# Moving the gate units of a gated-recurrence mixer ahead of its attention, and its gate arithmetic beside the attention

## The chip, the cores and the metric

The kernel runs on one core of a Trainium2 chip. The metric is the device time of one launch in microseconds (us); lower is better. Engines are named as the profile names them: PE is TensorE, DVE is VectorE, ACT is ScalarE, SP issues the weight transfers. Each engine works through its own list of instructions in order and stops at a semaphore wait until another engine has raised that semaphore.

## The reference, cut to what matters

The program is four transformer layers and then one diffusion-style block, all in float32. The change is in the mixer of that last block, which takes 256 latent tokens and 256 context tokens, 1024 features each:

```python
cq, ckv, kpe, hq, hi, hg, ff, fb = split(h @ w_in)      # h_lat and h_ctx
# attention group: 4 heads, 256 queries, 512 keys
q = rmsnorm(cq) @ w_uq;  k, v = rmsnorm(ckv) @ w_ukv    # rotary part from kpe and q
o_mla = softmax(q k^T) v                                 # in blocks of 128 queries
# recurrent group: 4 heads, forward with ff, backward with fb
f = lb + (1 - lb) * sigmoid(ff);  k = 1 - f;  g = log f
b = cumsum(g) in chunks of 64
A = mask((q exp(b - b_mid)) (k exp(b_mid - b))^T)
o = (q exp(b)) S + A v;  S = exp(b_end) S + (k exp(b_end - b))^T v   # S starts from the context
out = concat(o_mla, rmsnorm(o) * silu(hg)) @ w_out
```

## The kernel before, in words

All weights come as one stream of 1 MB units, [128, 2048] float32, through a ring of three buffers (`raw`). For a unit that is multiplied in full precision, ACT first writes its rounded upper part (`split_hi`, L344) and DVE the remainder (`split_lo`, L806); PE then makes each product of three matmuls (`product`, L1508 to L1510). The rings of the two parts also hold three units, so `split_hi` of a unit waits until PE has used the unit three before it. `ahead(u)` on ACT and on DVE does the splits up to two units beyond u at the place in the list where it is called, and the DVE split waits for that of ACT. The eight-bank PSUM tensor `PS` takes the results.

The last mixer (`last_mixer` on ACT, DVE and PE) uses 14 units: compressed keys/values, compressed queries, two units of `hi` (recurrent values, `HV`), two that carry the attention's up-projections, two of `hq`, two of `hg`, two of `ff` and two of `fb` (gates, `GK[0]` and `GK[1]`). Units of kind "both" cover latent and context tokens (48 matmuls of 512 columns), "one" the latents alone (48 of 256), "tokens" compute the transposed product (96 of 256).

The attention is eight items (4 heads, 2 query blocks), in a software pipeline. For item i, PE makes the scores S of item i (L1836, L1837), the transposes T of the probabilities of item i-1 (L1845) and the product O with the values of item i-2 (L1854). Between S and T stand, on DVE, the row maximum and its negation (L1301, L1302), on ACT the exponential (L688), and on DVE the reciprocal and the scaling (L1307, L1308); T(i-1) waits for that scaling, which DVE has after the maximum of item i. DVE copies T's result (L1311) and O's (L1315) out of PSUM. PE does a "one" unit and then two items, four times, then a "both" unit with each of the two tail items, then two more "both" units.

Only then come the gates: sigmoid (L723), bounds (L1340) and logarithm (L727) for both directions; then for each direction d the chain `1 - f`, suffix sums (L1356, eight linked scans), exponential (L730), context keys (L1359), chunk sums (L1364), differences (L1370), five exponentials (L732 to L739) and four products with queries and keys (L1377 to L1380). Meanwhile PE computes the modulation, 16 units of matmuls straight from `raw` (L1522), with the transposes of the context keys after the 6th and the 12th unit (L1877). The initial states (L1887) and the chunk recurrence follow.

Of the kernel before, what the change touches and what calls it, by code (L numbers as in the profile page):

```python
# [16 lines left out]
F32 = mybir.dt.float32  # L17
# [101 lines left out]
def program(nc, wst, vec, cst, xin, sgw, sgb, sbc, ctxin, ropes, out):  # L119
    with ExitStack() as ctx:  # L120
# [44 lines left out]
        MROW = AR[:, 2048:2560], AR[:, 4096:4608], AR[:, 4096:4608]  # L165
# [72 lines left out]
        HV = ar(16384, 4, 512)  # L238
# [7 lines left out]
        PB = ar(MW, 2, 512)  # L246
        PT = ar(MW + 1024, 2, 512)
        RP = ar(MW + 2048, 2, T)
        RT = [AR[0:64, MW + 2560:MW + 3584], AR[0:64, 4096:5120]]
        EQ = [ar(1024 * d, 4, T) for d in range(2)]  # L250
        W1, W2, W3 = (AR[:, 2048 + 1024 * i:3072 + 1024 * i] for i in range(3))
        M64 = ar(5120, 1024)
        ST = ar(7168, 2, 4, P)
        ATS = ar(2048, 2, 2, 256)
        KDS = ar(3072, 2, 512)
        QA = [GL[d][:, 1] for d in range(2)]
        KA = [GL[d][:, 0] for d in range(2)]
# [76 lines left out]
        def _(act):  # L334
# [291 lines left out]
            def last_mixer():  # L626
                def wide(n):
                    return 4 + 2 * (n % 2)
# [11 lines left out]

                act.wait_ge(S["lb_d"], 1)
# [14 lines left out]
                for i in range(2):  # L656

                    step()
                    b = wide(t.wide)
                    taken(HV[:, :, 256 * i:256 * i + 256], PS[:, b:b + 2, :].rearrange("p a (c f) -> p (a c) f", c=2))  # L660
                    if i == 0:
                        act.wait_ge(S["csum"], 2)
                        act.activation(RQ, PS[:, 1, 0:T], ACT.Sqrt, bias=vcol("eps", 0), scale=1.0 / 256)\
                            .then_inc(S["crms"], 1)
                step()
# [15 lines left out]
                t.u += 1  # L681

# [8 lines left out]
                n = 0  # L691
                for i in range(6):
                    step()
                    b = wide(t.wide)
                    if i < 4:
                        dst = HQ if i < 2 else HG
                        taken(dst[:, 2 * (i % 2):2 * (i % 2) + 2, :], PS[:, b, :].rearrange("p (a b) -> p a b", a=2))
                    else:
                        for s in range(2):
                            a = act.activation(GK[0][:, s, 2 * (i % 2):2 * (i % 2) + 2, :],  # L700
                                               PS[:, b:b + 2, s * T:(s + 1) * T], ACT.Copy)
                        a.then_inc(S["wide_taken"], 1)
                        t.wide += 1
                    for _ in range(2 if i < 4 else 0):
                        item(n)
                        n += 1

                act.wait_ge(S["mla_om"], 8)
                for i in range(2):
                    step()  # L710
                    b = wide(t.wide)
                    for s in range(2):
                        a = act.activation(GK[1][:, s, 2 * i:2 * i + 2, :], PS[:, b:b + 2, s * T:(s + 1) * T], ACT.Copy)
                    a.then_inc(S["wide_taken"], 1)
                    t.wide += 1
                act.activation(HG, HG, ACT.Silu).then_inc(S["hg_ready"], 1)
                silu_c(2)
# [3 lines left out]
                act.wait_ge(S["wide_taken"], t.wide)  # L721
                for d in range(2):
                    act.activation(GK[d], GK[d], ACT.Sigmoid).then_inc(S["sig_ready"], 1)  # L723
                act.preload_act_table_set("natural_log_exp_and_others")
                for d in range(2):
                    act.wait_ge(S["f_ready"], d + 1)
                    act.activation(GL[d], GK[d], ACT.Ln).then_inc(S["lf_ready"], 1)  # L727
                for d in range(2):
                    act.wait_ge(S["scan_r"], d + 1)
                    act.activation(W1, W1, ACT.Exp).then_inc(S["exp_r"], 1)  # L730
                    act.wait_ge(S["d1_ready"], d + 1)
                    act.activation(QA[d].rearrange("p h t -> p (h t)"), W2, ACT.Exp).then_inc(S["e1_ready"], 1)  # L732
                    act.activation(EQ[d].rearrange("p h t -> p (h t)"), W1, ACT.Exp).then_inc(S["e1_ready"], 1)
                    last = 0 if d else CH - 1
                    act.activation(EL[d], W1.rearrange("p (h c t) -> p h c t", h=4, c=4)[:, :, :, last], ACT.Exp)\
                        .then_inc(S["e1_ready"], 1)
                    act.wait_ge(S["e1_ready"], 4 * d + 3)
                    act.activation(W2, W2, ACT.Exp, scale=-1.0).then_inc(S["e1_ready"], 1)
                    act.activation(W3, W3, ACT.Exp, scale=-1.0).then_inc(S["e2_ready"], 1)  # L739
# [58 lines left out]
        def _(dve):  # L798
# [455 lines left out]
            def last_mixer():  # L1254
# [28 lines left out]

                cos, sin = RP[0:64, 0, :], RP[0:64, 1, :]
# [12 lines left out]

                def item(i):
# [5 lines left out]
                    if 1 <= i < 9:  # L1304
                        j = i - 1
                        dve.wait_ge(S["mla_p"], j + 1)
                        link(dve.reciprocal(PRS[:, j:j + 1], PSM[:, j:j + 1]))  # L1307
                        dve.tensor_scalar(PB[:, j % 2, :], PB[:, j % 2, :], PRS[:, j:j + 1], None, ALU.mult)\  # L1308
                            .then_inc(S["mla_pn"], 1)
                        dve.wait_ge(S["mla_t"], j + 1)  # L1310
                        dve.tensor_copy(PT[:, j % 2, :], PS[:, 2, :]).then_inc(S["mla_pt"], 1)  # L1311
                    if i >= 2:
                        j = i - 2
                        dve.wait_ge(S["mla_o"], j + 1)
                        dve.tensor_copy(QN[:, j // 2, (j % 2) * P:(j % 2 + 1) * P], PS[:, 3, 0:P])\  # L1315
                            .then_inc(S["mla_om"], 1)

                n = 0
                for i in range(6):
                    ahead(t.u)  # L1320
                    t.u += 1
                    for _ in range(2 if i < 4 else 1):
                        item(n)
                        n += 1
                for i in range(2):
                    ahead(t.u)
                    t.u += 1
                dve.wait_ge(S["op_hi"], t.op + 1)
                dve.wait_ge(S["mla_om"], 8)
                for k in range(4):  # L1330
                    ins = dve.tensor_tensor(XL[:, k, 0:T], QN[:, k, :], XH[:, k, 0:T].bitcast(F32), ALU.subtract)
                ins.then_inc(S["op_lo"], 1)

                link(dve.memset(M64, 1.0))
                link(dve.memset(M64.rearrange("p (a b) -> p a b", b=CH)[:, :, 0:1], 0.0))
                for d in range(2):
                    dve.wait_ge(S["sig_ready"], d + 1)
                    for h in range(4):
                        g = GK[d][:, :, h, :]
                        ins = dve.tensor_scalar(g, g, OML[:, d, h:h + 1], LBV[:, d, h:h + 1], ALU.mult, ALU.add)  # L1340
                    ins.then_inc(S["f_ready"], 1)
                for d in range(2):
                    dve.wait_ge(S["lf_ready"], d + 1)
                    link(dve.tensor_scalar(GK[d], GK[d], -1.0, 1.0, ALU.mult, ALU.add))

                    t1 = W1.rearrange("p (h t) -> p h t", h=4)
                    for h in range(4):
                        for half in range(2):
# [3 lines left out]
                            init = t1[:, h, before:before + 1] if half else 0.0  # L1352
                            g, o = GL[d][:, 1, h, lo:lo + P], t1[:, h, lo:lo + P]
# [3 lines left out]
                    dve.tensor_tensor(t1, t1, GL[d][:, 1], ALU.subtract).then_inc(S["scan_r"], 1)  # L1357
                    dve.wait_ge(S["exp_r"], d + 1)
                    dve.tensor_tensor(GK[d][:, 1], GK[d][:, 1], t1, ALU.mult).then_inc(S["kw_ready"], 1)  # L1359
                    dve.wait_ge(S["kw_ready"], d + 1)  # L1360

                    g = GL[d][:, 0].rearrange("p h t -> p (h t)")
                    if d == 0:
                        link(dve.tensor_tensor_scan(W1, M64, g, 0.0, ALU.mult, ALU.add))  # L1364
                    else:
                        link(dve.tensor_tensor_scan(W1[:, ::-1], M64, g[:, ::-1], 0.0, ALU.mult, ALU.add))
                    b = W1.rearrange("p (c t) -> p c t", t=CH)
                    mid, end = (CH // 2, 0) if d else (CH // 2 - 1, CH - 1)
                    for tt, at in ((W2, mid), (W3, end)):
                        ins = dve.tensor_tensor(tt.rearrange("p (c t) -> p c t", t=CH), b,  # L1370
# [3 lines left out]
                    ins.then_inc(S["d1_ready"], 1)  # L1374
                    dve.wait_ge(S["e1_ready"], 4 * d + 4)
                    dve.wait_ge(S["e2_ready"], d + 1)
                    link(dve.tensor_tensor(QA[d], QA[d], HQ, ALU.mult))  # L1377
                    link(dve.tensor_tensor(EQ[d], EQ[d], HQ, ALU.mult))
                    link(dve.tensor_tensor(KA[d], W2.rearrange("p (h t) -> p h t", h=4), GK[d][:, 0], ALU.mult))
                    dve.tensor_tensor(GK[d][:, 0], W3.rearrange("p (h t) -> p h t", h=4), GK[d][:, 0], ALU.mult)\  # L1380
                        .then_inc(S["qk_ready"], 1)
# [946 lines left out]
```

## Time and profile before

| what | value |
|---|---|
| median of 3 runs (range) | 1943.76 us (1943.08 to 1943.85) |
| the profiled execution: time, span | 1942.99 us, 1941.2 us |
| busy in the span: PE, DVE, ACT | 1803.3, 1216.6, 868.2 us |
| mean granted TensorE clock | 0.965 of full speed |
| attention items in the trace | about 1470.8 to 1554.8 us |
| modulation units in the trace | 1580.2 to 1637.2 us |

The profile is of one execution. A busy PE is not necessarily a PE at its peak, and PEclk is the granted clock as a share of 2.4 GHz; its other level is 0.50, 1.2 GHz. An idle stretch matters only on the engine that the end waits for.

### The profile page before, as it was taken

To read this page: it belongs to the slowest core of one execution; us is meant where nothing else is said; L and a number is where in the kernel's file an instruction comes from. 1 tells how busy PE (TensorE), PEld (TensorE's weight loads), DVE (VectorE), ACT (ScalarE), POOL (GpSimd) and SP (SyncE) were. 2 spreads that over 40 slices of the span, in tenths; PEclk is the share of its full clock that TensorE was granted. 3 is DMA by queue.
4 is the path that set the end of the run, shared out by engine and by line. 5 is a ranking of instruction groups with operands and counts; after the bars stand their busy time and mean duration, and the time that the engine had idled before them with its cause. 6 is when DMAs were issued, how large, how long until landed. Compare 5 with 4: busy or idle time off the path is not lost.

```text
span 1941.2 us, 35498 instructions
## 1 busy us (share of the span) xinstructions
PE 1803.3 (93%) x14787; PEld 1675.4 (86%) x14798; DVE 1216.6 (63%) x1511; ACT 868.2 (45%) x981; POOL 163.1 (8%) x130
## 2 busy tenths in 40 slices
PE   6999999989899977999999997999798999889997
PEld 6989999889899856999989887999675765879997
DVE  5447777867877688577775356777634336564544
ACT  4455555564454402555553455666433133034333
POOL 1001000108500422000010010000000000000000
PEclk9999999999999989999999898999999899899999
DMA  6404545435455324445445222545213126125552
GB/s 244 167 11 163 192 175 191 177 131 177 154 189 179 126 74 168 174 159 183 177 162 185 87 98 101 194 174 193 87 44 130 65 93 254 66 84 189 182 176 84
DMA packets 39618, 284.42 MB, mean 147 GB/s; under 512 B 4528, under 2 KB 4528, under 8 KB 5360
## 3 DMA queue, kind: packets, MB, share of 16 engines
q1 hardware_dynamic: 38880, 279.94, 40.1%
q10 hardware_dynamic: 656, 3.28, 0.4%
q8 instruction: 65, 1.06, 0.2%
q14 instruction: 17, 0.14, 0.0%
HBM read 282.15 MB, written 1.05 MB: 146 GB/s over the span
## 4 chain that ended last, share of the span: by engine, by line
PE 73%; DVE 14%; ACT 6%; issue 3%; POOL 2%; DMA 1%; POOLq 0%; DVEq 0%; ACTq 0%; SPq 0%
PE PS L1508 20%; PE PS L1510 19%; PE PS L1509 19%; DVE wlo L806 4%; ACT whi L344 3%; PE PS L1522 2%; DVE AR L945 2%; PE PS L1691 1%; PE PS L1599 1%; PE PS L1701 1%; POOL AR L2203 1%; ACT AR L436 1%; DMA raw<-wst 1%; PE PS L2046 1%; PE PS L2017 1%
## 5 line engine op out<-in xcount | busy, mean ns | idle before, releaser
L1508 PE MATMUL PS<-XH,whi 128*128 128x256 f32 (+2 forms) x2696 | 787.5, 292 | 44.2 <-DVE wlo L806 23.2
L1509 PE MATMUL PS<-XL,whi 128*128 128x256 f32 (+2 forms) x2696 | 778.9, 289 | 0.0
L1510 PE MATMUL PS<-XH,wlo 128*128 128x256 f32 (+2 forms) x2696 | 778.8, 289 | 0.0
L806 DVE TENSOR_TENSOR wlo<-raw,whi 128x2048 fp32r<-128x2048 f32 x240 | 558.7, 2331 | 230.5 <-ACT whi L344 230.3
L1508 PEld LDWEIGHTS PS<-XH,whi 128*128 128x128 f32 (+1 forms) x2696 | 523.4, 194 | 55.7 <-issue 34.2
L1509 PEld LDWEIGHTS PS<-XL,whi 128*128 128x128 f32 (+1 forms) x2696 | 523.7, 194 | 4.3 <-issue 0.2
L1510 PEld LDWEIGHTS PS<-XH,wlo 128*128 128x128 f32 (+1 forms) x2696 | 523.1, 194 | 4.2
L344 ACT ACTIVATE whi<-raw 128x2048 fp32r<-128x2048 f32 x240 | 456.1, 1902 | 83.8 <-PE PS L1510 52.5
L1508 PE MATMUL PS<-HH,whi 128*128 128x256 f32 x880 | 252.1, 287 | 13.1 <-DVE HL L965 8.5
L1509 PE MATMUL PS<-HL,whi 128*128 128x256 f32 x880 | 251.1, 285 | 0.0
L1510 PE MATMUL PS<-HH,wlo 128*128 128x256 f32 x880 | 251.0, 285 | 0.0
L1508 PEld LDWEIGHTS PS<-HH,whi 128*128 128x128 f32 x880 | 170.9, 194 | 14.9 <-DVE HL L965 9.5
L945 DVE SCALAR_TENSOR_TENSOR AR<-AR,VEC 128x255 f32<-128x255 f32 (+1 forms) x352 | 161.5, 500 | 15.6 <-ACT AR L436 4.7
L1509 PEld LDWEIGHTS PS<-HL,whi 128*128 128x128 f32 x880 | 171.2, 195 | 0.0
L1510 PEld LDWEIGHTS PS<-HH,wlo 128*128 128x128 f32 x880 | 171.1, 194 | 0.0
L439 ACT ACTIVATE AR<-AR 128x256 f32<-128x256 f32 x88 | 36.7, 418 | 255.7 <-DVE AR L945 255.7
L2203 POOL TENSOR_TENSOR AR<-AR 128x512 f32<-128x512 f32 x24 | 56.1, 2338 | 931.7 <-ACT AR L388 931.6
L436 ACT ACTIVATE AR<-AR,VEC 128x256 f32<-128x256 f32 x176 | 95.6, 590 | 85.0 <-DVE AR L931 85.0
L1522 PE MATMUL PS<-raw,SM 128*32 128x256 f32 x384 | 83.7, 389 | 4.1 <-issue 3.7
L931 DVE TENSOR_TENSOR AR<-PS,SM 128x512 f32<-128x512 f32 x88 | 60.7, 690 | 34.4 <-PE PS L1510 31.0
L1522 PEld LDWEIGHTS PS<-raw,SM 128*32 128x32 f32 x384 | 40.5, 112 | 43.5 <-issue 8.1
L1508 PE MATMUL PS<-whi,XH 128*128 128x256 f32 x256 | 73.1, 285 | 1.4 <-DVE XL L850 1.4
(330 smaller groups left out, 1751.1 us busy)
## 6 DMA issues: line engine op xcount, KB each, us to landing
raw<-wst SPq DMA_DIRECT2D x264, 1024.0 KB, 4.8
XT<-x_in SPq DMA_DIRECT2D x2, 512.0 KB, 5.9
AR<-sbc ACTq DMA_DIRECT2D x1, 1024.0 KB, 6.9
AR<-ctxin ACTq DMA_DIRECT2D x1, 1024.0 KB, 5.7
y_out<-XT SPq DMA_DIRECT2D x1, 1024.0 KB, 3.9
AR<-sgw ACTq DMA_DIRECT2D x1, 512.0 KB, 3.6
AR<-sgb ACTq DMA_DIRECT2D x1, 512.0 KB, 4.4
CST<-cst SPq DMA_DIRECT2D x1, 480.0 KB, 8.2
```

The lines of the kernel that those rows point to most:

```text
L344: act.activation(whi[:, r, :], raw[:, u % RING, :], ACT.Copy).then_inc(S["w_hi"], 1)
L436: a = act.activation(CA[:, j % 2, i, :], UA[:, j % 2, i, :], ACT.Identity, bias=cb, scale=w2)
L439: act.activation(SG[:, j % 2, :], CA[:, j % 2, 1, :], ACT.Silu).then_inc(S["silu_ready"], 1)
L806: dve.tensor_tensor(wlo[:, r, :], raw[:, u % RING, :], whi[:, r, :].bitcast(F32), ALU.subtract)\
L931: dve.tensor_tensor(UA[:, j % 2], bank, RSTD.unsqueeze(1).broadcast_to([P, 2, T]), ALU.mult)\
L945: ins = dve.scalar_tensor_tensor(y, UA[:, j % 2, i, 0:T - back], w, y, ALU.mult, ALU.add)
L1508: pe.matmul(dst, sh, mh, start=first, stop=False, **kw)
L1509: pe.matmul(dst, sh, ml, start=False, stop=False, **kw)
L1510: return pe.matmul(dst, sl, mh, start=False, stop=last, **kw)
L1522: mm = pe.matmul(PS[32 * (g // 2):32 * (g // 2) + 32, bank, (g % 2) * 256:(g % 2) * 256 + 256], SCP[:, k, :], raw[:, t.u % RING, k * 256:( ...
L1599: mm = pe.matmul(PS[:, 6, 0:T], ones, SQ[:, k, :], start=(k == 0), stop=(k == KT - 1))
L2203: ins = pool.tensor_tensor(SQ[:, 0:2, :], SQ[:, 0:2, :], SQ[:, 2 * mp:2 * mp + 2, :], ALU.add)
```

## The change

The order of the 14 units becomes: keys/values, queries, two `ff` units, the two with the up-projections, two `fb`, two `hq`, two `hg`, two `hi`. PE computes the `hq` and `hg` units in halves, one half after each of the eight items; the two `hi` units come last before the modulation. ACT and DVE do the sigmoid, bounds and logarithm of both directions before the items, and the steps of both chains between the items, written out by hand. The silu for the modulation moves to the start of the mixer. The probabilities' transposed copy `PT` has one buffer instead of two, the chunk sums are two scans of 512 instead of one of 1024, and buffers are moved in the arena. The work itself is the same.

```diff
 # ACT
+                act.wait_ge(S["wide_taken"], 4)
+                act.activation(GK[0], GK[0], ACT.Sigmoid).then_inc(S["sig_ready"], 1)
+                for i in range(2):
+                    gates(1, i)
+                act.wait_ge(S["wide_taken"], t.wide)
+                act.activation(GK[1], GK[1], ACT.Sigmoid).then_inc(S["sig_ready"], 1)
+                act.preload_act_table_set("natural_log_exp_and_others")
+                act.wait_ge(S["roped"], 2)
+                for d in range(2):
+                    act.wait_ge(S["f_ready"], d + 1)
+                    act.activation(GL[d], GK[d], ACT.Ln).then_inc(S["lf_ready"], 1)
...
+                for i in range(8):
+                    if i == 2:
+                        context_decay(0)
+                    if i == 4:
+                        decays(0)
+                    if i == 7:
+                        context_decay(1)
+                    ahead(t.u)
+                    item(i)
+                    if i % 2:
+                        used(t.u)
+                        t.u += 1
+                        dst = HQ if i < 4 else HG
+                        taken(dst[:, i - 1 - 4 * (i // 4):i + 1 - 4 * (i // 4), :],
+                              PS[:, wide(t.wide), :].rearrange("p (a b) -> p a b", a=2))
+                ahead(t.u)
+                decays(1)
 # DVE
+                for i in range(10):
+                    if i % 2 == 0 and i < 8:
+                        ahead(t.u)
+                        t.u += 1
+                    item(i)
+                    if i == 1:
+                        context_sums(0)
+                    if i == 2:
+                        context_keys(0)
+                    if i == 3:
+                        chunk_sums(0)
+                    if i == 4:
+                        queries(0)
+                    if i == 5:
+                        keys(0)
+                    if i == 6:
+                        context_sums(1)
+                    if i == 7:
+                        context_keys(1)
+                    if i == 8:
+                        ahead(t.u)
+                chunk_sums(1)
...
+                queries(1)
+                keys(1)
 # PE
                 unit("both", True)
                 t.op += KT
+                unit("one")
                 csum(0, 512)
-                unit("one")
-                unit("tokens")
+                unit("both")
                 csum(1, T)
-                unit("tokens")
+                unit("both")
...
-                n = 0
-                for i in range(6):
-                    unit("one" if i < 4 else "both")
-                    for _ in range(2 if i < 4 else 1):
-                        item(n)
-                        n += 1
                 for i in range(2):
                     unit("both")
-
+                for i in range(10):
+                    item(i)
+                    if i < 8:
+                        if i % 2 == 0:
+                            b = pair()
+                            slot = unit_ready(t.u)
+                        for k in range(KT):
+                            m = i % 2
+                            mm = product(PS[:, b, m * T:(m + 1) * T], w(slot, k * 256 + m * P, k * 256 + m * P + P), x(k),
+                                         k == 0, k == KT - 1)
+                        if i % 2:
+                            mm.then_inc(S["w_used"], 1)
+                            t.u += 1
+                for i in range(2):
+                    unit("tokens")
```

`context_sums` is `1 - f`, the eight scans and the subtraction; `context_decay` the exponential after them; `chunk_sums` the chunk scans and the two differences; `decays` the five exponentials; `context_keys`, `queries` and `keys` the products.

DVE before, from the copy of the first transposes (L1311) to the third item's: the split for the next unit, then the maximum, the scaling and the copies of the items.

```order
L1311 COPY AR<-PS 128x512 [waits mla_t]
L806 TENSOR_TENSOR wlo<-raw,whi 128x2048 [waits w_hi]
L1301 TENSOR_REDUCE SM<-PS 128x1 [waits mla_s]
L1302 TENSOR_SCALAR SM<-SM 128x1 [waits link]
L1307 RECIPROCAL SM<-SM 128x1 [waits mla_p]
L1308 TENSOR_SCALAR AR<-AR,SM 128x512 [waits link]
L1311 COPY AR<-PS 128x512 [waits mla_t]
L1315 COPY AR<-PS 128x128 [waits mla_o]
```

DVE with the change at the same place (the changed kernel's line numbers: L1345 is the copy of the transposes, L821 the split, L1331 the maximum, L1338 the scaling, L1342 the copy of O).

```order
L1345 COPY AR<-PS 128x512 [waits mla_t]
L1353 TENSOR_SCALAR AR<-AR 128x2048 [waits lf_ready]
L1363 SCALAR_TENSOR_TENSOR AR<-CST,AR 128x128 [waits link] x8
L1364 TENSOR_TENSOR AR<-AR 128x1024 [waits link]
L821 TENSOR_TENSOR wlo<-raw,whi 128x2048 [waits w_hi]
L1331 TENSOR_REDUCE SM<-PS 128x1 [waits mla_s]
L1332 TENSOR_SCALAR SM<-SM 128x1 [waits link]
L1337 RECIPROCAL SM<-SM 128x1 [waits mla_p]
L1338 TENSOR_SCALAR AR<-AR,SM 128x512 [waits link]
L1342 COPY AR<-PS 128x128 [waits mla_o]
L1345 COPY AR<-PS 128x512 [waits mla_t]
```

The ten instructions of `context_sums` now stand between a transposes' copy and the next split and maximum.

ACT before, over the first four items: pairs of exponentials (L688) with a split (L344) and a copy of a unit's result (L631) between the pairs.

```order
L688 ACTIVATE AR,SM<-PS,SM 128x512 [waits mla_mx] x2
L344 ACTIVATE whi<-raw 128x2048 [waits w_used,w_loaded1]
L631 ACTIVATE AR<-PS 128x512 [waits w_used]
L688 ACTIVATE AR,SM<-PS,SM 128x512 [waits mla_t,mla_mx] x2
L344 ACTIVATE whi<-raw 128x2048 [waits w_used,w_loaded2]
```

ACT with the change, over the first six items (L709 is the item's exponential, L346 the split, L633 the copy, L714 `context_decay`, L720 to L727 `decays`).

```order
L709 ACTIVATE AR,SM<-PS,SM 128x512 [waits mla_mx] x2
L633 ACTIVATE AR<-PS 128x512 [waits w_used]
L714 ACTIVATE AR<-AR 128x1024 [waits scan_r]
L346 ACTIVATE whi<-raw 128x2048 [waits w_used,w_loaded0]
L709 ACTIVATE AR,SM<-PS,SM 128x512 [waits mla_t,mla_mx] x2
L633 ACTIVATE AR<-PS 128x512 [waits w_used]
L720 ACTIVATE AR<-AR 128x1024 [waits d1_ready]
L722 ACTIVATE SM<-AR 128x16
L725 ACTIVATE AR<-AR 128x1024 [waits e1_ready]
L726 ACTIVATE AR<-AR 128x1024
L727 ACTIVATE AR<-AR 128x1024
L346 ACTIVATE whi<-raw 128x2048 [waits w_used,w_loaded1]
```

The copy of a unit's result and the exponentials of the chain now stand ahead of the split, and the split ahead of the items' exponentials.

## Rows read from the trace of the kernel before

**Rows 1.** The page: chain that ended last, share of the span by engine.
```profile
PE 73%; DVE 14%; ACT 6%; issue 3%; POOL 2%; DMA 1%; POOLq 0%; DVEq 0%; ACTq 0%; SPq 0%
```
**Rows 2.** Busy time by stretch: items, modulation's start, its rest; PEclk is the clock.
```profile
1470.80:1535.00 64.20, 53.24 (x272) 38.91 (x272) 27.74 (x50) 17.10 (x25) 0.00 (x0) 0.89 0.22 78
...
1580.20:1586.10 5.90, 5.89 (x14) 2.46 (x15) 3.86 (x10) 5.87 (x7) 0.00 (x0) 0.50 0.00 0
1586.10:1637.30 51.20, 50.76 (x260) 26.33 (x258) 38.05 (x44) 16.85 (x17) 0.00 (x0) 1.00 0.80 301
```
**Rows 3.** Timeline of PE over the fourth item, a "one" unit, the fifth.
```profile
1489.13 1.02 PE L1836 MATMUL PS<-AR 128*128 128x512 f32 x2
1490.08 1.12 PE L1837 MATMUL PS<-AR 64*128 64x512 f32 x2
1492.77 0.66 PE L1845 MATMUL PS<-CST,AR 128*128 128x128 f32 x4 [1.56 <-DVE AR L1308]
1493.27 1.06 PE L1854 MATMUL PS<-AR 128*128 128x128 f32 x8
1494.08 0.36 PE L1508 MATMUL PS<-XH,whi 128*128 128x256 f32 x1
...
1499.92 1.02 PE L1836 MATMUL PS<-AR 128*128 128x512 f32 x2
```
**Rows 4.** Waits of PE, 1465 to 1576 us: total, times, longest.
```profile
PE PS L1845 <- DVE AR L1308: 11.0, 7, 1.6
```
**Rows 5.** Groups of DVE over the eight items: busy us, mean ns.
```profile
L806 DVE TENSOR_TENSOR wlo<-raw,whi 128x2048 fp32r<-128x2048 f32 x6 | 13.7, 2289 | 2.8 <-ACT whi L344 2.7
L1311 DVE COPY AR<-PS 128x512 f32<-128x512 f32 x8 | 5.5, 692 | 14.3 <-PE PS L1845 14.3
...
L1315 DVE COPY AR<-PS 128x128 f32<-128x128 f32 x8 | 2.3, 292 | 11.5 <-PE PS L1854 11.5
```
**Rows 6.** Timeline of DVE in the forward chain, and the backward chain's last product.
```profile
1589.61 1.23 DVE L1344 TENSOR_SCALAR AR<-AR 128x2048 f32<-128x2048 f32 x1 [1.22 <-ACT AR L727]
1590.87 3.88 DVE L1356 TENSOR_TENSOR_SCAN AR<-CST,AR 128x128 f32<-128x128 f32 x8
1594.79 1.22 DVE L1357 TENSOR_TENSOR AR<-AR 128x1024 f32<-128x1024 f32 x1
...
1598.39 2.29 DVE L1364 TENSOR_TENSOR_SCAN AR<-AR 128x1024 f32<-128x1024 f32 x1
1600.72 2.48 DVE L1370 TENSOR_TENSOR AR<-AR 128x1024 f32<-128x1024 f32 x2
...
1634.20 1.23 DVE L1380 TENSOR_TENSOR AR<-AR 128x1024 f32<-128x1024 f32 x1
```
**Rows 7.** Timeline of ACT: an item, the last gate unit, sigmoids, logarithms, an exponential.
```profile
1492.16 0.69 ACT L688 ACTIVATE AR<-PS,SM 128x512 f32<-128x512 f32 x1 [4.25 <-DVE SM L1302]
...
1492.84 1.90 ACT L344 ACTIVATE whi<-raw 128x2048 fp32r<-128x2048 f32 x1
...
1576.55 1.08 ACT L713 ACTIVATE AR<-PS 128x512 f32<-128x512 f32 x2 [9.73 <-PE PS L1510]
1577.65 1.28 ACT L716 ACT_TABLE_LOAD   x1
...
1582.64 3.71 ACT L723 ACTIVATE AR<-AR 128x2048 f32<-128x2048 f32 x2
...
1587.67 3.71 ACT L727 ACTIVATE AR<-AR 128x2048 f32<-128x2048 f32 x2
1596.05 1.06 ACT L730 ACTIVATE AR<-AR 128x1024 f32<-128x1024 f32 x1 [4.67 <-DVE AR L1357]
```
**Rows 8.** Timeline of PE: the first column sums, the modulation's start, the initial states.
```profile
1402.36 1.98 PE L1776 MATMUL PS<-AR,CST 128*128 128x512 f32 x4 [2.20 <-ACT AR L653]
...
1580.21 18.66 PE L1522 MATMUL PS<-raw,SM 128*32 128x256 f32 x80 [3.70 <-issue]
...
1637.20 3.84 PE L1887 MATMUL PS<-AR 128*128 128x128 f32 x32
```

More of the change, by code:

```diff
@@ L638, in step @@
                     t.u += 1
+                silu_c(2)
                 act.wait_ge(S["lb_d"], 1)
@@ L711, in last_mixer @@
                     b = wide(t.wide)
[L712 to L715, printed above, removed]
+                    taken(HV[:, :, 256 * i:256 * i + 256], PS[:, b:b + 2, :].rearrange("p a (c f) -> p (a c) f", c=2))
                 act.activation(HG, HG, ACT.Silu).then_inc(S["hg_ready"], 1)
-                silu_c(2)
+                act.wait_ge(S["mla_om"], 8)
                 for k in range(4):
@@ L720, in last_mixer @@
                 a.then_inc(S["op_hi"], 1)
[L721 to L739, printed above, removed]
                 t.u = sum(MODS[1])
@@ L1282, in last_mixer, with rates @@
                 t.u += 1
+                def rates(d):
+                    dve.wait_ge(S["sig_ready"], d + 1)
+                    for h in range(4):
+                        g = GK[d][:, :, h, :]
+                        ins = dve.tensor_scalar(g, g, OML[:, d, h:h + 1], LBV[:, d, h:h + 1], ALU.mult, ALU.add)
+                    ins.then_inc(S["f_ready"], 1)
                 cos, sin = RP[0:64, 0, :], RP[0:64, 1, :]
@@ L1296, in last_mixer @@
                     dve.wait_ge(S["roped"], i + 1)
+                for i in range(2):
+                    ahead(t.u)
+                    t.u += 1
+                link(dve.memset(M64, 1.0))
+                link(dve.memset(M64.rearrange("p (a b) -> p a b", b=CH)[:, :, 0:1], 0.0))
+                rates(0)
+                rates(1)
                 def item(i):
@@ L1332, in last_mixer @@
[L1332 to L1341, printed above, removed]
@@ L1342, in last_mixer, with context_sums @@
-                for d in range(2):
+                        dve.tensor_copy(PT, PS[:, 2, :]).then_inc(S["mla_pt"], 1)
+                    if i == 9:
+                        dve.wait_ge(S["mla_o"], 8)
+                        dve.tensor_copy(QN[:, 3, P:2 * P], PS[:, 3, 0:P]).then_inc(S["mla_om"], 1)
+                def context_sums(d):
                     dve.wait_ge(S["lf_ready"], d + 1)
                     link(dve.tensor_scalar(GK[d], GK[d], -1.0, 1.0, ALU.mult, ALU.add))
-                    t1 = W1.rearrange("p (h t) -> p h t", h=4)
```

145 lines of the change are left out of this document (74 added, 71 removed).

## The prediction

> **What bounds the kernel now.** I read the page's chain first, then the busy time by stretch over the last mixer, then PE's waits there and the timelines of PE, DVE and ACT. The chain is PE's for 73% of the span [rows 1], so an edit counts by what PE waits for. While the eight attention items run, PE is busy for 53.2 of 64.2 us, and DVE and ACT for only 27.7 and 17.1 [rows 2]: by shares there is room beside PE for the gate chains. But PE's idle time there is of one kind: seven waits, 11.0 us in all, none over 1.6 us, each a transpose T waiting for DVE's scaling [rows 4]. One such step is S, ended at 1491.20, then 1.57 us for the maximum, the reciprocal and the scaling, then T [rows 3]. The path from S to T runs through DVE, so whatever is put ahead of a maximum on DVE lengthens that wait, however idle DVE is on average.
>
> The gate chains cost PE little today. They run from the sigmoid at 1582.64 [rows 7] to the last product, ended at 1635.43 [rows 6], while PE does its modulation from 1580.21 to 1637.20 [rows 8] and is busy for 56.65 of the 57.1 us [rows 2]. The chains are hidden. What the old order does cost is the 3.70 us wait ahead of the modulation [rows 8], the low clock behind it, 5.9 us at 0.50, that is 1.2 GHz, after which the stretch runs at 1.00 [rows 2], and a 2.20 us wait at the first column sums [rows 8].
>
> **The change part by part.** PE's matmuls are the same in both orders; only waits and the clock differ. The time for each item's T is counted from the T before it.
>
> What PE does by itself between two T: T and O take 1493.27 + 1.06 - 1492.77 = 1.6 us, of which 0.3 is drain; half of a "one" unit is (1499.92 - 1494.08) / 2 = 2.9; S is 2.1 with its drain [rows 3]. That is 6.3 us, and 5.5 where there is no O yet.
>
> (1) First T. After the second `fb` unit ACT does two copies 1.1, a sigmoid 1.9, a table load 1.3, two logarithms 3.7 and the split 1.9, in sum 9.9 [rows 7]; DVE's split, 2.3 [rows 5], waits for that of ACT and stands ahead of the first maximum. Then follow the maximum (0.85 with its negation, read off the 1.57), the exponential 0.7 and the remaining 0.7 to the scaled probabilities. Together 14.5. PE has two S and one half unit, 7.1. Wait: 7.4; the handoffs between so many steps add 0.3, so 7.7.
>
> (2) Second T. From the first T: T 0.7, the copy 0.7, `context_sums` 1.2 + 3.9 + 1.2 [rows 5, 6], `context_decay` 1.1 and the split 1.9 on ACT [rows 7], the DVE split 2.3, and 1.6 to T: 14.6. PE's own 5.5. Wait 9.2. The split is late because ACT has the exponential ahead of it, and DVE's maximum is late because DVE has the split ahead of it.
>
> (3) Third and fifth T. `context_keys` (1.2) and `queries` (two of 1.2) fit beside half a unit and S, 5.0 us. Wait 1.6 each, as today. Were that cover gone, they would cost their 1.2 and 2.5.
>
> (4) Fourth T. T and O 1.6, their copies 0.3 and 0.7, the chunk scans 2.3 and differences 2.5, five exponentials on ACT, four of the size of the one at 1.06 and a small one, 4.4, the two splits 1.9 and 2.3, and 1.6: 17.6 [rows 3, 5 to 7]. Less 6.3: wait 11.3.
>
> (5) Sixth T. The next unit's split on ACT stands behind the copy of a unit that PE ends with this half: 0.6 (half of the two copies and a little), 1.9, 2.3, 1.6 are 6.4, against S alone, 2.1. Wait 4.3. Today a whole unit of 5.8 us covers the splits.
>
> (6) Seventh T: `context_sums` of the other direction without a split: 1.6 + 0.3 + 0.7 + 6.3 + 1.6 = 10.5, less 6.3. Wait 4.2. The eighth T and the last O: 0.8.
>
> These waits sum to 7.7 + 9.2 + 1.6 + 11.3 + 1.6 + 4.3 + 4.2 + 0.8 = 40.7, against 11.0: **+29.7 us**.
>
> (7) Gains. The first column sums stand behind the query unit: -2.2. The modulation waits only for the last copy, 1.1, instead of 3.70: -2.6. It comes behind two dense "tokens" units and 1.1 us of idleness, so I expect it at 1.00 from its start, which gives back half of 5.9: -3.0. Together -7.8.
>
> (8) Costed at nothing. The silu at the start adds a table load, 1.3, ahead of the third unit's split; two units of 6 and 12 us hide it, and without them it would cost the 1.3. The backward chain's second part (scans, differences, exponentials, products, about 14 us) stands beside the two "tokens" units of some 11.5 us each and is complete long before its transposes in the modulation; without that cover it would be 14. The single `PT` makes a copy wait for O, which (4) and (6) hold. The weight stream has the same units, with those read from `raw` at the same positions, so SP's queue waits where it waited. Behind the modulation the order is as before.
>
> (9) The clock between the items. Today it stands at 0.89 there [rows 2], which is 0.11 x 64.2 / 0.5 = 14 us at 0.50 and 7.0 us lost. I take the same 7.0 with the change. Below: the low stretches fall into the new waits or are hidden by the DVE path, -7.0. Above: behind each of the five waits over 4 us stands what stands behind the 3.70 us wait today, 5.9 us at 0.50, a loss of 2.95, five times 14.7, so +7.7.
> The Trainium skill, "TensorE: Matmul & The Clock Gate", section "HAM oscillation — how this bites in real kernels", says that short bursts of matmuls separated by waits are throttled anew in each burst, so that the price is paid at every wait. By it the upper bound holds; today's seven waits of 1.6 us, with a mean of 0.89 and not 0.50, bear it out only in part.
>
> Sum: 1942.99 (the profiled execution's own time) + 29.7 - 7.8 = 1964.9. The median of the runs lies 0.8 above that execution, within this sum's rounding, so I say **1965 us**.
>
> **The rivals.** *Faster: the chains fill idle time.* DVE is idle for 36 us and ACT for 47 of the items' 64 [rows 2], and the two chains have some 34 us of DVE work (1.2 + 3.9 + 1.2 + 1.2 + 2.3 + 2.5 and four of 1.2, twice [rows 6]). Were the scaling never behind them, the waits would stay at 11.0 and the gains alone be left: 1942.99 - 7.8 = 1935.2. Against it stands that DVE takes its list in order, and that the new entries stand between one item's copy and the next one's maximum. It decides where the waits of (1) to (6) sum to under 18.8 us instead of 40.7. 5 in 100.
>
> *No change.* The waits sum to about 19, because the splits are not in line: were those of (1), (2), (4) and (5) done earlier, 4.2 us each, 16.8 fall away and 1948 is left; only with further overlap does it come to 1943. The lists speak against it. 2 in 100 for within 0.2%, which is about what a measurement of this kernel can tell from no change.
>
> *Slower still: the clock.* PE runs whole rounds between items at 1.2 GHz. One round is 6.3 us, eight are 50; if none of that hides behind DVE, it costs up to 50 - 7.0 = +43, 2008. Today's 0.89 with waits of 1.6 us speaks for some of it; that the five long waits are set by DVE and ACT, on which PE's slowness between hardly acts, speaks against most. Beyond 1975: 10 in 100.
>
> *The chains also run late into the modulation*, so that PE waits for the context keys at its 6th unit: they would have to be 20 us later than worked out. Negligible.
>
> **How the numbers follow.** The forecast, with its bounds of -7.0 and +7.7 for the clock and about 2 for the handoffs, spans 1956 to 1975 and has 83 in 100. The range is that of the likeliest case, 1956 to 1975, which leaves 17 out: 10 above, 7 below. Slower 83 + 10 = 93, same 2, faster 5.
>
> **What would show it.** Right: PE's waits for the scaling (L1338 in the changed kernel) rise from 11 to about 40 us in the same count, three near 8 to 11; the items take some 90 us instead of 84 with half the other work in them; the modulation starts about 25 us later, with a wait of about 1 us before it and no 0.50 at its start, and takes about 53 us. Wrong: if the DVE split of the next unit is found ahead of its list's place, if the modulation still starts at 0.50 (then 3 us more), or if the waits stay under 20.

## The result and the profile after

The change makes the kernel slower: 1965.88 us, median of 4 runs (1963.58 to 1968.21), against 1943.80 in 4 runs of the kernel before beside them (1943.08 to 1944.06). The ratio is 1.0114, with a 95% interval of 1.0097 to 1.0132. The profiled execution took 1967.1 us with a span of 1965.3, against 1942.99 and 1941.2: +24.1 between the two traces, +22.1 between the medians.

TensorE's (PE's) waits in the changed kernel from 1400 to 1610 us, the last mixer up to the modulation (the time waited, how often, the longest), answer to [rows 4]:

```profile
PE PS L1893 <- DVE AR L1338: 37.1, 7, 10.7
PE PS L1570 <- ACT AR L633: 1.1, 1, 1.1
PE PS L1902 <- DVE AR L1345: 1.0, 1, 1.0
```

Seven waits for the scaling as before, and 37.1 us instead of 11.0. PE's timeline has them one by one (start, duration, and in brackets the idle time before it and who ended it), with the transposes T at L1893, then the last output product, the start of the modulation and the initial states, which answer to [rows 3] and [rows 8]:

```profile
1498.85 1.12 PE L1893 MATMUL PS<-CST,AR 128*128 128x128 f32 x4 [7.71 <-DVE AR L1338]
...
1513.66 1.12 PE L1893 MATMUL PS<-CST,AR 128*128 128x128 f32 x4 [8.04 <-DVE AR L1338]
...
1524.01 0.66 PE L1893 MATMUL PS<-CST,AR 128*128 128x128 f32 x4 [1.64 <-DVE AR L1338]
...
1541.00 1.12 PE L1893 MATMUL PS<-CST,AR 128*128 128x128 f32 x4 [10.66 <-DVE AR L1338]
...
1551.34 0.66 PE L1893 MATMUL PS<-CST,AR 128*128 128x128 f32 x4 [1.64 <-DVE AR L1338]
...
1562.03 1.12 PE L1893 MATMUL PS<-CST,AR 128*128 128x128 f32 x4 [4.35 <-DVE AR L1338]
...
1573.52 1.12 PE L1893 MATMUL PS<-CST,AR 128*128 128x128 f32 x4 [3.03 <-DVE AR L1338]
...
1581.83 1.16 PE L1902 MATMUL PS<-AR 128*128 128x128 f32 x8 [0.98 <-DVE AR L1345]
...
1607.12 19.57 PE L1570 MATMUL PS<-raw,SM 128*32 128x256 f32 x96 [1.11 <-ACT AR L633]
...
1648.59 13.17 PE L1570 MATMUL PS<-raw,SM 128*32 128x256 f32 x64 [0.68 <-DMA raw<-wst]
1661.69 3.84 PE L1943 MATMUL PS<-AR 128*128 128x128 f32 x32
```

The two T with the long chain pieces ahead of them wait 8.04 and 10.66 us; the two with only key or query products of the chain and no split wait 1.64, about as before. Behind each long wait T takes 1.12 us instead of 0.66.

What DVE (VectorE) does in the second of these waits, the one that ended at 1513.66:

```profile
1500.01 0.69 DVE L1345 COPY AR<-PS 128x512 f32<-128x512 f32 x1 [1.21 <-PE PS L1893]
1500.62 1.22 DVE L1353 TENSOR_SCALAR AR<-AR 128x2048 f32<-128x2048 f32 x1
1501.87 3.88 DVE L1363 TENSOR_TENSOR_SCAN AR<-CST,AR 128x128 f32<-128x128 f32 x8
1505.78 1.23 DVE L1364 TENSOR_TENSOR AR<-AR 128x1024 f32<-128x1024 f32 x1
1509.93 2.29 DVE L821 TENSOR_TENSOR wlo<-raw,whi 128x2048 fp32r<-128x2048 f32 x1 [2.92 <-ACT whi L346]
1512.14 0.68 DVE L1331 TENSOR_REDUCE SM<-PS 128x1 f32<-128x512 f32 x1
```

And ACT (ScalarE) in the same place:

```profile
1507.04 1.06 ACT L714 ACTIVATE AR<-AR 128x1024 f32<-128x1024 f32 x1 [2.70 <-DVE AR L1364]
1508.01 1.89 ACT L346 ACTIVATE whi<-raw 128x2048 fp32r<-128x2048 f32 x1
```

Read it upwards from the maximum at 1512.14. It waits for nothing but its turn: DVE's split (L821) stands ahead of it, and that was idle for 2.92 us for ACT's split, which stands behind the exponential of the chain (L714), which had waited 2.70 us for the chain's products on DVE. The chain's piece and the weight split, which have nothing to do with each other, have become one series across two engines, with PE at its end.

The windows of the items and of the modulation in the changed kernel (length; busy us and count of PE, weight loads, DVE, ACT, POOL; granted clock; DMA share; GB/s) answer to [rows 2]:

```profile
1484.50:1582.00 97.50, 59.47 (x313) 46.87 (x312) 52.52 (x85) 29.73 (x37) 0.00 (x0) 0.79 0.12 43
...
1607.10:1661.70 54.60, 53.75 (x273) 27.80 (x273) 3.88 (x6) 4.74 (x7) 0.00 (x0) 1.00 0.78 282
```

The stretch of the items takes 97.5 us, with PE busy for 59.5 and DVE for only 52.5 of them; before, the 64.2 us of [rows 2] held the scores of all eight items and seven of the eight T, with PE busy for 53.2. The modulation now runs at clock 1.00 from its start, without the 5.9 us at 0.50.

The difference adds up so. The scaling waits with that of the last O are 38.1 instead of 11.0: +27.1. The wait at the first column sums (2.20) is gone and that of the modulation fell from 3.70 to 1.11: -4.8. 1.1 us is there already at the mixer's first matmul (1387.36 and 1388.43). That makes +23.4 of the +26.9 by which the modulation starts later (1580.21 to 1607.12); 3.5 are left for slower matmuls between the items. The modulation is 2.4 shorter (57.0 to 54.6), and so the initial states start 24.5 later.

Where the slower matmuls stand shows in windows of the changed kernel: the second long wait, PE's own work behind it, PE's work behind the next, short wait, and the fourth T's wait.

```profile
1505.62:1513.66 8.04, 0.01 (x2) 0.01 (x1) 4.96 (x7) 3.47 (x4) 0.00 (x0) 0.69 0.07 8
1513.66:1522.37 8.71, 8.71 (x40) 7.13 (x40) 2.02 (x3) 0.17 (x2) 0.00 (x0) 0.70 0.28 113
1524.01:1530.34 6.33, 6.33 (x40) 4.75 (x40) 4.67 (x6) 0.76 (x3) 0.00 (x0) 1.00 0.00 0
1530.34:1541.00 10.66, 0.00 (x2) 0.00 (x1) 4.51 (x6) 6.54 (x8) 0.00 (x0) 0.60 0.06 7
```

The same 40 matmuls take 8.71 us behind a long wait and 6.33 behind a short one. From the mixer's first matmul to the initial states, before and after:

```profile
1387.36:1637.20 249.84, 231.78 (x1175) 162.78 (x1175) 106.77 (x145) 79.78 (x91) 0.00 (x0) 0.95 0.30 112
...
1388.43:1661.69 273.26, 232.54 (x1174) 166.57 (x1175) 105.64 (x147) 79.97 (x91) 0.00 (x0) 0.92 0.28 103
```

The stretch is 23.4 us longer and PE is busy for only 0.8 of that: most of what it loses between the items it gets back at the modulation's start. The rest, 22.7, is idle time.

### The profile page after: what moved, and what is told of

Read it like the earlier page. It is cut to its first block, busy times and chain, and to the rows that moved or that the text cites. A ratio compares the mean times of both kernels' runs of the same rounds, so it can differ in the third digit from the quotient of the medians.

```text
span 1965.3 us, 35503 instructions
## 1 busy us (share of the span) xinstructions
PE 1806.4 (92%) x14787; PEld 1680.4 (86%) x14798; DVE 1214.9 (62%) x1513; ACT 868.5 (44%) x981; POOL 163.0 (8%) x130
## 4 chain that ended last, share of the span: by engine, by line
PE 71%; DVE 16%; ACT 6%; issue 4%; POOL 2%; DMA 1%; POOLq 0%; DVEq 0%; ACTq 0%; SPq 0%
PE PS L1556 19%; PE PS L1557 19%; PE PS L1558 19%; DVE wlo L821 4%; ACT whi L346 3%; DVE AR L960 2%; PE PS L1570 2%; PE PS L1739 1%; PE PS L1647 1%; DMA raw<-wst 1%; PE PS L1749 1%; POOL AR L2259 1%; ACT AR L438 1%; PE PS L1985 1%; PE PS L1902 1%
## 5 line engine op out<-in xcount | busy, mean ns | idle before, releaser
L1556 PE MATMUL PS<-XH,whi 128*128 128x256 f32 (+1 forms) x2696 | 788.7, 293 | 42.3 <-DVE wlo L821 23.3
L1557 PE MATMUL PS<-XL,whi 128*128 128x256 f32 (+1 forms) x2696 | 779.3, 289 | 0.0
L1558 PE MATMUL PS<-XH,wlo 128*128 128x256 f32 (+1 forms) x2696 | 778.9, 289 | 0.0
L821 DVE TENSOR_TENSOR wlo<-raw,whi 128x2048 fp32r<-128x2048 f32 x240 | 558.8, 2332 | 246.5 <-ACT whi L346 246.4
L1556 PEld LDWEIGHTS PS<-XH,whi 128*128 128x128 f32 x2696 | 524.1, 194 | 55.0 <-issue 32.7
L1557 PEld LDWEIGHTS PS<-XL,whi 128*128 128x128 f32 x2696 | 524.3, 194 | 4.4 <-issue 0.2
L1558 PEld LDWEIGHTS PS<-XH,wlo 128*128 128x128 f32 x2696 | 523.6, 194 | 4.2
L346 ACT ACTIVATE whi<-raw 128x2048 fp32r<-128x2048 f32 x240 | 456.1, 1902 | 124.7 <-DMA raw<-wst 63.0
```

The costliest lines, as they stand in the source:

```text
L346: act.activation(whi[:, r, :], raw[:, u % RING, :], ACT.Copy).then_inc(S["w_hi"], 1)
L821: dve.tensor_tensor(wlo[:, r, :], raw[:, u % RING, :], whi[:, r, :].bitcast(F32), ALU.subtract)\
L1556: pe.matmul(dst, sh, mh, start=first, stop=False, **kw)
L1557: pe.matmul(dst, sh, ml, start=False, stop=False, **kw)
L1558: return pe.matmul(dst, sl, mh, start=False, stop=last, **kw)
```

## The experiments

The theory: the time is lost because the pieces of the chains, and the weight splits behind them, stand on DVE's and ACT's lists between one item's copy and the next one's maximum, while PE has nothing independent to do between S and T. Rivals: it is the mere amount of added work on the two engines; it is PE's clock; it is the halving of the units. Four kernels ran on one chip beside 1943.45 us for the kernel before (17 runs), the four others on another beside 1943.60 (11 runs).

**The weight split ahead of the chain's piece.** In the changed kernel, on ACT alone; no work is added or removed.

```diff
                 for i in range(8):
+                    ahead(t.u)
                     if i == 2:
                         context_decay(0)
...
-                    ahead(t.u)
                     item(i)
```

> The change, with one edit: ACT does the next unit's split ahead of the forward chain's exponentials between the items instead of behind them. Same work. List theory (each wait is what stands ahead of the next maximum in the lists of DVE and ACT): DVE finds its split's input ready, so the second T's wait falls by about 3 us (the exponential of 1.06 and the split of 1.9 leave the path), the fourth's by about 6 (five exponentials, 4.4, and the split), the others stay: 9 us less, 1957 against 1966. Clock theory (the loss lies in PE's low clock between items, not in the waits): the waits shorten but the time gains under 3 us.

1956.99 us (1956.16 to 1962.38, 6 runs), ratio to before 1.0071 [1.0058, 1.0084]: 8.9 less than the change. PE's waits, and its timeline at the second and the fourth T:

```profile
PE PS L1893 <- DVE AR L1338: 28.1, 7, 7.7
```

```profile
1510.56 1.11 PE L1893 MATMUL PS<-CST,AR 128*128 128x128 f32 x4 [4.98 <-DVE AR L1338]
...
1531.67 1.12 PE L1893 MATMUL PS<-CST,AR 128*128 128x128 f32 x4 [4.55 <-DVE AR L1338]
```

8.04 became 4.98 and 10.66 became 4.55; the waits sum to 9.0 us less, and the time follows. The amount of work is the same, so amount alone is not the cause: the place of three calls in a list is worth 9 of the 22 us.

**Both chains behind the items.** All chain steps after the logarithms, on DVE and ACT, stand behind the eighth item, beside the "tokens" units and the modulation; units, sigmoids and logarithms stay where the change put them.

```diff
                     item(i)
-                    if i == 1:
-                        context_sums(0)
-                    if i == 2:
-                        context_keys(0)
...
+                for d in range(2):
+                    context_sums(d)
+                    context_keys(d)
+                    chunk_sums(d)
+                    queries(d)
+                    keys(d)
```

> The change, with all steps of both gate chains on DVE and ACT moved behind the eight items, beside the last two token units and the modulation; gate units, sigmoids and logarithms stay ahead of the items, query units in halves between them. Same work. List theory: the first T still waits about 8 us, the waits that held chain steps fall to the split's 4.3 or the plain 1.6, in sum 38 to about 27, and nothing new waits in the modulation, because the chains, 51 us, have 23 us of token units and 40 of modulation: 12 to 14 us less, 1952 to 1954. A rival, that the new unit order itself costs (halves, late values): stays above 1960.

1952.49 us (1951.38 to 1954.79, 5 runs), ratio 1.0044 [1.0031, 1.0057]: 13.4 less than the change, and still slower than before. PE's waits and timeline:

```profile
PE PS L1880 <- DVE AR L1336: 25.2, 7, 7.7
```

```profile
1498.02 1.11 PE L1880 MATMUL PS<-CST,AR 128*128 128x128 f32 x4 [7.71 <-DVE AR L1336]
...
1509.14 1.12 PE L1880 MATMUL PS<-CST,AR 128*128 128x128 f32 x4 [4.28 <-DVE AR L1336]
...
1519.61 0.66 PE L1880 MATMUL PS<-CST,AR 128*128 128x128 f32 x4 [1.57 <-DVE AR L1336]
```

So the chains between the items cost some 13 us. What stays in the waits has two parts: the first T, which waits for sigmoid, logarithms and split as in the change (7.71), and every second T after it, which waits 4.28 us. ACT ahead of the first of these:

```profile
1502.98 0.60 ACT L633 ACTIVATE AR<-PS 128x512 f32<-128x512 f32 x1 [4.95 <-PE PS L1545]
1503.48 1.90 ACT L346 ACTIVATE whi<-raw 128x2048 fp32r<-128x2048 f32 x1
```

The next unit's split stands behind the copy of the unit that PE has just ended, so that only the scores S cover it; before, a whole unit did. The chains are not the whole loss. No run has the halves behind the items on the kernel before, so the price of this order is read from this trace and not from an edit of its own.

**PE's half unit between S and T.** The kernel above, with the half query unit issued between the scores of item i and the transposes of item i - 1, instead of behind the item.

```diff
                             .then_inc(S["mla_s"], 1)
+                        half(i)
                     if 1 <= i < 9:
...
                 for i in range(10):
                     item(i)
-                    if i < 8:
```

> As the kernel with the chains behind the items, and PE makes the half of a query unit between an item's scores S and the transposes T of the item before, instead of behind the item. Same work. List theory: 2.9 us of matmuls cover the 1.57 us from S to T and part of the splits; of the waits only the first, about 5, and some 1 us here and there remain: about 18 us less than with the chains behind, 1934, below the kernel before. Clock theory: with no waits left the granted clock stays at 1.00 between the items as well and a few us more are gained. If the waits are not set by the order of PE's own list, nothing changes.

1928.35 us (1927.40 to 1932.32, 5 runs), ratio 0.9920 [0.9907, 0.9933]: 24.1 less than the kernel it was made from, by the place of eight half units on one engine. PE's waits, and the window of the items:

```profile
PE PS L1881 <- DVE AR L1336: 6.2, 2, 4.6
```

```profile
1484.50:1552.00 67.50, 60.30 (x369) 45.94 (x368) 33.12 (x64) 23.69 (x30) 0.00 (x0) 0.97 0.22 78
```

Of seven waits two are left, 19.0 us fewer, about the 18 that were expected. The other 5 come with the clock: the window of the items of the kernel above,

```profile
1484.50:1570.00 85.50, 59.27 (x328) 47.22 (x328) 29.80 (x57) 22.77 (x29) 0.00 (x0) 0.84 0.14 50
```

had 0.84, this one has 0.97. With the chains out of the way the halves are no fault in themselves; their place was.

**The small moves alone, on the kernel before.** The first column sums behind the query unit, and the silu at the mixer's start: the two edits from which the prediction drew its gains.

```diff
+                silu_c(2)
                 act.wait_ge(S["lb_d"], 1)
...
-                csum(0, 512)
                 unit("one")
+                csum(0, 512)
```

> The kernel before, with two small moves of the change alone: the first column sums behind the query unit, and the silu for the modulation at the mixer's start. Same work. As the prediction's gains have it, -2.2 and -2.6 and up to -3.0 for the clock: 1936 to 1939. A rival: the gate chains behind it start no earlier, since ACT's and DVE's lists are as they were, and end at the same distance behind the last gate unit, so PE waits for the context keys and the initial states instead, and only the 2.2 of the column sums and about 0.5 more are left: 1941.

1939.84 us (1936.58 to 1943.31, 12 runs), ratio 0.9979 [0.9969, 0.9988], -3.6: between the two expectations. PE's waits from 1400 to 1700 us:

```profile
PE PS L1845 <- DVE AR L1308: 11.0, 7, 1.6
...
PE PS L1877 <- DVE AR L1359: 3.7, 2, 2.7
...
PE PS L1522 <- ACT AR L714: 1.2, 1, 1.2
```

The waits at the column sums and at the modulation's start fall as forecast, but PE, now earlier, waits 3.7 us inside the modulation for the context keys: -7.8 + 3.7 is -4.1. The profiled execution was a late one (1942.66 us; its mixer starts at 1392.93 instead of 1387.36), so I compare from the mixer's first matmul to the initial states:

```profile
1392.93:1638.40 245.47, 228.79 (x1175) 161.75 (x1175) 106.42 (x145) 81.13 (x92) 0.00 (x0) 0.97 0.31 114
```

That is 4.4 us less than the 249.84 of before. In the old place the chains are hidden with little to spare.

**The waits filled.** The changed kernel, with matmuls on zeros into a bank that T then overwrites, ahead of the five long waits. The work is useless; it keeps PE busy.

```diff
+                        for _ in range({0: 24, 1: 26, 3: 34, 5: 13, 6: 8}.get(j, 0)):
+                            pe.matmul(PS[:, 2, :], ZB[:, 0:P], ZB[:, :], start=True, stop=True)
+                        pe.wait_ge(S["mla_pn"], j + 1)
```

> The change, with idle matmuls of zeros (bfloat16, 512 columns, into the bank that the next transposes overwrite) put ahead of the five long-waiting T: 24, 26, 34, 13 and 8 of them, each 0.2 to 0.25 us at the upper level, 65 to 75% of the wait. Added work without use. If the low clock between the items has a price of its own (7 us in the prediction's sum), PE keeps 2.4 GHz through the waits, S, T, O and the halves behind them run at full speed, and the time falls by 5 to 8 us, to about 1959. If the waits hide PE's slowness, it stays within 2 us of the change. If the fillers run past the wait, it gets slower.

1962.31 us (1960.86 to 1962.48, 4 runs), ratio 1.0093 [1.0077, 1.0108]: 3.6 less than the change, between the two expectations. The intervals of the two ratios overlap, so the traces must bear it out. The window of the items, and PE's group of the filling matmuls (total busy us, mean ns; they overlap, so that 100 of 379 ns fill 22.4 us):

```profile
1484.50:1578.00 93.50, 77.73 (x418) 53.49 (x422) 52.52 (x85) 28.44 (x35) 0.00 (x0) 0.93 0.13 45
```

```profile
L1892 PE MATMUL PS<-ZB 128*128 128x512 bf16 x100 | 22.4, 379 | 0.8 <-issue 0.8
```

The mean clock rose from 0.79 to 0.93. From the mixer's first matmul to the initial states, and the first three T:

```profile
1387.26:1655.93 268.67, 251.14 (x1275) 173.01 (x1280) 105.65 (x147) 79.75 (x91) 0.00 (x0) 0.97 0.29 104
```

```profile
1497.54 1.12 PE L1895 MATMUL PS<-CST,AR 128*128 128x128 f32 x4 [2.43 <-DVE AR L1338]
...
1512.35 0.66 PE L1895 MATMUL PS<-CST,AR 128*128 128x128 f32 x4 [2.26 <-DVE AR L1338]
...
1520.41 0.63 PE L1895 MATMUL PS<-CST,AR 128*128 128x128 f32 x4 [1.73 <-DVE AR L1338]
```

The stretch is 4.6 us shorter than the 273.26 of the change, and PE's work without the fillers takes 228.7 instead of 232.5. A low clock would cost (1 - 0.79) x 97.5 = 20.5 us in the change if PE had worked all through the window, and 6.5 here; 14 of that taken away gave back about 4. The reason stands in the lines. From the first T to the second it is 14.81 us in both kernels: DVE and ACT set it. From the second to the third, where PE's own work sets it, 10.35 became 8.06. And the low clock of the waits themselves (0.69 over 8.04 us, 0.60 over 10.66) costs nothing.

**The half unit between S and T, in the changed kernel.** The edit of the third experiment, with the chains left between the items.

> The change as it is (chains between the items), with PE's half of a query unit between S and T. Same work. List theory: the long waits are set by DVE and ACT and keep their length whatever PE does in them; only the plain 1.6 us waits and about 3 us of the first and the sixth go: 5 us less, 1961. A rival, that PE's order alone was at fault (the half unit placed behind the item instead of in the wait): as large a gain as with the chains behind the items, 20 us and more, 1945 or less.

1962.52 us (1961.13 to 1967.09, 5 runs), ratio 1.0096 [1.0080, 1.0113]: only 3.4 less than the change, which is near the scatter of the runs (from the mixer's first matmul to the initial states its trace has 268.5 us, 4.8 less). PE's waits:

```profile
PE PS L1894 <- DVE AR L1338: 30.7, 6, 10.5
```

The longest is still 10.5 (10.66 before the edit). With the chain pieces in the lists, DVE and ACT set an item's time, and where PE does its part matters little; without them the same edit is worth 24 us. The rival that the place of the half unit alone was the fault falls.

**The same placement on the kernel before.** Query units in halves between S and T; everything else as before.

> The kernel before, with nothing but this: each query unit in halves, a half between an item's S and the T before it. Same work, the gate units stay behind. List theory: the seven waits of 1.6 us, 11.0 in all, shrink to about 1.5, and the clock that dips behind them stays at 1.00 (up to 7 us more); the gates and the modulation shift as one: -10 to -16 us, 1928 to 1934.

1933.62 us (1932.22 to 1938.46, 6 runs), ratio 0.9948 [0.9933, 0.9963], -10.0. PE's waits from 1400 to 1610 us:

```profile
PE PS L1837 <- DVE AR L1296: 3.9, 1, 3.9
PE PS L1523 <- issue: 3.7, 1, 3.7
...
PE PS L1847 <- DVE AR L1309: 0.8, 1, 0.8
```

The 11.0 us of [rows 4] shrink to 0.8, and 3.9 come back at the first S, which has no unit ahead of it now and waits for the rotated part of the queries: a net of 6.3. The rest is in the clock. From the mixer's first matmul to the initial states:

```profile
1388.16:1629.04 240.88, 228.60 (x1175) 159.93 (x1175) 106.22 (x145) 80.45 (x91) 0.00 (x0) 0.96 0.31 118
```

Of the 9.0 us that this is shorter than before, 5.8 are idle time, with 0.8 of new wait ahead of the initial states in it, and 3.2 are PE's own work, the same matmuls in 228.6 instead of 231.8 us.

**Gates behind the items too.** The third experiment, with sigmoids, bounds and logarithms also moved behind the eighth item; the gate units and their copies stay ahead of it.

```diff
-                act.activation(GK[0], GK[0], ACT.Sigmoid).then_inc(S["sig_ready"], 1)
...
                 ahead(t.u)
+                act.activation(GK[0], GK[0], ACT.Sigmoid).then_inc(S["sig_ready"], 1)
...
-                rates(0)
-                rates(1)
...
+                rates(0)
+                rates(1)
                 for d in range(2):
```

> As the kernel with the chains behind the items and the halves between S and T, and the sigmoids, bounds and logarithms are moved behind the items as well (one table load more). Of the change, the gate units ahead, the values last and the two small moves are left. Same work. List theory: the first T's wait, 4.6 us there, falls to about 1, the rest hides beside the token units: 4 to 5 us less, 1923 to 1925. A rival: the whole gate arithmetic, some 60 us behind the items, comes too late for the modulation's transposes, and PE waits there: no gain.

1920.89 us (1920.79 to 1926.48, 4 runs), ratio 0.9879 [0.9864, 0.9895]: the fastest of all, 22.7 under the kernel before and 45.0 under the change. PE's waits, and the window of the items:

```profile
PE PS L1880 <- DVE AR L1333: 2.4, 2, 1.6
PE PS L1556 <- ACT AR L633: 1.1, 1, 1.1
```

```profile
1484.50:1548.00 63.50, 60.16 (x378) 46.52 (x377) 31.03 (x61) 26.68 (x33) 0.00 (x0) 1.00 0.23 83
```

PE is busy for 60.2 of 63.5 us at clock 1.00, and there is no wait for the context keys: the 3.7 us of the fourth experiment don't come. That the two "tokens" units, which stand between the items and the modulation in this order, give the chains the time is the likely reason; no run takes them away.

## Why the prediction was right

The forecast of 1965 met 1965.9, by the mechanism it named.

- *Steps (1), (3), (5), the first, third, fifth and sixth T:* 7.71, 1.64 twice and 4.35, against 7.7, 1.6 and 4.3. The series read off the lists was right to a tenth.
- *Steps (2) and (4), the second and the fourth T:* 8.04 and 10.66 against 9.2 and 11.3. The order is as predicted (products, exponential, split on ACT, split on DVE, maximum), and the first experiment, which breaks only that order, takes 9.2 us from the two. The waits were 1.8 too long. For the second the path through DVE and ACT was right, 14.8 us from T to T against 14.6, but PE's own part took 6.8 instead of 5.5 at the low clock and filled more of it; for the fourth PE's part was right (6.3) and the path 0.6 shorter, 17.0 against 17.6.
- *Step (6):* 3.03 and 0.98 against 4.2 and 0.8. Here the path was longer than forecast, 11.5 against 10.5, since T and O themselves ran slowly at its head, and PE's part longer still, 8.5 against 6.3. All waits together are 38.1 against 40.7.
- *Step (7), gains:* the column sums' wait vanished, the modulation's is 1.1, its start is at full clock; 7.2 us in all against 7.8. They stood only because the chains were moved as well: alone they are worth 3.6 (fourth experiment). The first experiment prices half of the rival *no change*: two of the four splits done earlier take away 9.2, where the rival put 8.4; those of (1) and (5) were not moved by themselves. The rival *faster*, 1935, counted the gains right for this order but its condition, waits unchanged at 11.0, was missed by 27 us.
- *Step (8):* no wait for the context keys and the start of the modulation as forecast; the wait for a weight transfer inside the modulation is 0.7 against 0.4 before.
- *Step (9), the clock:* taken as unchanged, bounds -7.0 and +7.7; with the 3.5 us that the sum of waits leaves open it lies some 3.5 above the middle, and the filled waits gave back about as much. Behind each of the five waits over 3 us T took 1.12 us, behind the two of 1.64 it took 0.66. The Trainium skill, "TensorE: Matmul & The Clock Gate", section "HAM oscillation — how this bites in real kernels", says that bursts between waits are throttled anew in each burst; this trace agrees for the long waits. For short ones the traces are mixed: in that of the fourth experiment two T behind waits of 1.57 us took 1.11 and 1.00. What it costs depends on who sets the next T: PE's own parts behind long waits are 8.71, 8.70 and 8.46 us instead of 6.3, and ahead of the third and the fifth T, which PE sets, that is paid in full (10.35 and 10.34 us from T to T against 7.9), while ahead of the second, the fourth and the sixth the interval is within 0.6 of the forecast. The rival *slower still*, up to 2008, falls.

The sum was made for the profiled execution, and there it is 2.2 low, 1964.9 against 1967.1; that the median came within a microsecond is in part luck. Waits 2.6 too high and the clock 3.5 too low nearly cancel, and in part they are one thing: slower matmuls fill a wait that others set. The sign that the items would take some 90 us was missed with 97.5: eight rounds of 6.3 and the waits are 91, and the 7.0 of step (9) are not in it. What the prediction has in its steps (1) and (5) but does not add up is that over a third of the loss is not the chains': 13.4 us go with them, the rest stays with units in halves whose splits are covered worse, and with the gate work ahead of the first item.

That the mixer's first matmul is 1.1 us later in the trace of after is no cost of the change: the kernel of the fifth experiment, which has the change's program up to there, starts it at 1387.26, and the ten traces lie between 1387.26 and 1393.12. Not tried by themselves are the one buffer of `PT` and the value units at the end.

## What to carry to other kernels

Idle share of an in-order engine is no room: ask what stands ahead of the one instruction that the bottleneck waits for, and keep long independent work, and above all work that itself waits for another engine, out of that place. Where the bottleneck waits for a round trip through other engines, give it its own independent work inside the round trip, between request and answer, not behind the answer; here that was worth 10 us on the kernel before, and 24 once the lists were clean. It was worth only 3.4 while they were not: remove the slowest leg first.

## What the runs showed of the hardware that was not expected

Useless matmuls in five waits, 22.4 us of added PE work, made the kernel some 3.6 us faster, while the granted clock between the items rose from 0.79 to 0.93. At 0.79 over 97.5 us the engine stood at its lower level of 1.2 GHz for (1 - 0.79) x 97.5 / 0.5 = 41 us, which half speed would price at 20.5. Nearly half of that, 9.8, lay inside the five waits themselves (0.75 over 7.71 us, 0.69 over 8.04, 0.60 over 10.66, 0.75 over 4.35, 1.00 over 3.03), and part of the rest ahead of a T that DVE and ACT set. A low clock cost time here where PE's own work lay on the path to the next T, and none where DVE and ACT alone set it.
